# Transformer block on 8 cores: the other half's rows as bf16, the norm vector folded into the latent weights

### What does this kernel compute?

```python
h = rmsnorm(x, attn_norm_g)                 # y = x * rsqrt(mean(x*x) + eps) * g
z = h @ w_in
c_q, c_kv, k_rope, gate_b, gate_c, sc_h = split(z)      # c_kv: 512 columns, k_rope: 64
kv = rmsnorm(c_kv, kv_a_norm_g) @ w_kv_b
k_pe = apply_rope(k_rope, cos, sin)
# attention over all 4096 positions, gated conv3, x += merged @ w_o
# x += conv-FFN(rmsnorm(x)); final rmsnorm
```

### Which lines change?

The other half's rows are now loaded by GpSimd's queue, which converts f32 to bf16 on the way, straight into eight `hX` buffers; nothing multiplies them by g. In its place the rows of `W5` are multiplied by g once (`w5g`): the weights are loaded a second time in f32, in four parts of 1.3 MB into two staging buffers, and VectorE scales them into `W5` while block 4 is worked on. For blocks 5 to 12, VectorE copies the latents out of PSUM (`zx`), ScalarE squares the copies two at a time, VectorE adds up the squares of x (`sum`, in bf16) where GpSimd did, placed behind the latents' copies, and SyncE issues the swaps of the rope key in place of ScalarE. In own blocks the square of the next block's last piece comes after the last query step. The diff, with small helpers and waits cut:

```diff
...
             steps += [("ev", b, m) for m in range(4)]
-            if nxt:
+            if b == 4:
+                steps += [("w5g", 0), ("w5g", 1)]
+            else:
                 steps.append(("prep", b + 1, 0))
             steps += [("q", b, 0), ("ms", b), ("nkv", b), ("rope", b)]
-            if nxt:
+            if b < 4:
                 steps.append(("prep", b + 1, 1))
             steps += [("q", b, 1), ("swap", b), ("qev", b, 0)]
-            if nxt:
+            if b == 4:
+                steps += [("w5g", 2), ("prep", 5, 0), ("sum", 5, 0)]
+            else:
                 steps.append(("prep", b + 1, 2))
             steps += [("q", b, 2), ("qev", b, 1), ("radd", b)]
-            if nxt:
+            if b == 4:
+                steps += [("prep", 5, 1), ("sum", 5, 1)]
+            steps += [("q", b, 3), ("qev", b, 2), ("qev", b, 3)]
+            if b == 4:
+                steps += [("w5g", 3), ("prep", 5, 2), ("sum", 5, 2), ("prep", 5, 3), ("sum", 5, 3)]
+            else:
                 steps.append(("prep", b + 1, 3))
-            steps += [("q", b, 3), ("qev", b, 2), ("qev", b, 3)]
         else:
...
             if nxt:
-                steps.append(("prep", b + 1, 1))
+                steps += [("sum", b + 1, 0), ("prep", b + 1, 1)]
             steps.append(("P", b, 2))
             if nxt:
-                steps.append(("prep", b + 1, 2))
+                steps += [("sum", b + 1, 1), ("prep", b + 1, 2)]
             steps.append(("P", b, 3))
...
             if nxt:
-                steps.append(("prep", b + 1, 3))
+                steps += [("sum", b + 1, 2), ("prep", b + 1, 3), ("sum", b + 1, 3)]
     b = NB - 1
...
     xo = row("xo", [[128, 4, 411]] * 4, F32, Y0, 6592)
-    xx = row("xx", [[128, 4, 256]] * 4, F32, Y0, 4096)
-    hX = row("hX", [[128, 4, 256]] * 4, BF16, Y0 + 16384, 2048)
-    Tk = [at("Tk0", [128, 411], F32, H0 + 66688), at("Tk1", [128, 411], F32, Y0 + 26368)]
-    sbs = at("sbs", [128, 4, 411], BF16, Y0 + 28032)
-    sbx = row("sbx", [[128, 4, 256]] * 2, BF16, Y0 + 28032, 2048)
+    hX = row("hX", [[128, 4, 256]] * 8, BF16, Y0, 2048)
+    stg = [at("stg0", [128, 5, 4, 128], F32, Y0), at("stg1", [128, 5, 4, 128], F32, Y0 + 16384)]
+    sqx2 = at("sqx2", [128, 4, 411], BF16, Y0 + 16384)
+    Tk = [at("Tk0", [128, 411], F32, H0 + 66688), at("Tk1", [128, 411], F32, Y0 + 26624)]
+    sbs = at("sbs", [128, 4, 411], BF16, Y0 + 28288)
+    sbx = row("sbx", [[128, 4, 256]] * 2, BF16, Y0 + 28288, 2048)
     R = at("R", [128, NE], F32, W0)
...
             e.wait_ge(name, V(name, kind, *ev))
+        elif kind == "L" and ev[0] >= 5:
+            e.wait_ge("zx", V("zx", *ev))
         else:
...
             return "xo%d" % i, xo[i]
-        return "xx%d" % j, xx[j]
+        i = 4 + (j + 1) % 4 if b % 2 else j
+        return "xx%d" % i, hX[i]
 
...
         return sbs if BLOCKS[b][0] else sbx[b % 2]
+
+    def sqbuf(b, j):
+        return sqx2 if b > 5 and j % 2 == 1 else sqx
+
+    def summed(b):
+        return ("sa", "sb") if b < 5 else ("xs", "xs")
+
+    def copied(b):
+        return "zc" if b < 5 else "zx"
 
...
                 own, c0, n = BLOCKS[b]
-                e.wait_ge("w5%d" % j, V("w5%d" % j))
-                e.wait_ge("hp", V("hp", b, j))
+                if own:
+                    e.wait_ge("w5%d" % j, V("w5%d" % j))
+                    e.wait_ge("hp", V("hp", b, j))
+                else:
+                    e.wait_ge("hp", V("hp", "w5g", j))
+                    nm, xt = xslot(b, j)
+                    e.wait_ge(nm, V(nm, b, j))
                 for m in range(5):
...
                     for k in range(4):
-                        rhs = hT[:, 4 * j + k, c0:c0 + n] if own else hX[j][:, k, 0:n]
+                        rhs = hT[:, 4 * j + k, c0:c0 + n] if own else xslot(b, j)[1][:, k, 0:n]
                         t = e.op.matmul(ps[bk][:, 0:n], W5[:, j, m, k, :], rhs, start=j == 0 and k == 0,
...
                 freed(e, before)
-                e.wait_ge("sb", V("sb", b, 3))
+                nm = summed(b)[1]
+                e.wait_ge(nm, V(nm, b, 3))
                 for j in range(4):
...
                 e.wait_ge(nm, V(nm, b, j))
-                if (b, j) != (0, 0):
-                    i = PIECES.index((b, j))
-                    e.wait_ge("sa", V("sa", *PIECES[i - 1]))
-                e.op.activation(sqx[:, :, 0:n], xt[:, :, 0:n], AF.Square).then_inc(S("sqx"), tick("sqx", b, j))
+                i = PIECES.index((b, j))
+                if i == 25:
+                    e.wait_ge("hp", V("hp", "w5g", 3))
+                elif i > 0:
+                    o = PIECES[i - (2 if i > 25 else 1)]
+                    e.wait_ge(summed(o[0])[0], V(summed(o[0])[0], *o))
+                e.op.activation(sqbuf(b, j)[:, :, 0:n], xt[:, :, 0:n], AF.Square).then_inc(S("sqx"), tick("sqx", b, j))
             elif s[0] == "ev":
...
                 if b > 0:
-                    nm, w = zfree(b)
-                    e.wait_ge(nm, V(nm, w, m))
+                    if b < 5:
+                        nm, w = zfree(b)
+                        e.wait_ge(nm, V(nm, w, m))
                     e.wait_ge("nps", V("nps", "nq" if BLOCKS[b - 1][0] else "nkv", b - 1))
...
                 e.op.activation(vst[:, 0:n], vst[:, 0:n], AF.Exp, scale=-0.5).then_inc(S("s"), tick("s", kind, b))
-            elif s[0] == "swap":
+            elif s[0] == "swap" and s[1] < 5:
                 b = s[1]
...
                 own, c0, n = BLOCKS[b]
+                if not own:
+                    continue
                 nm, xt = xslot(b, j)
                 e.wait_ge(nm, V(nm, b, j))
-                if b == 5:
-                    e.wait_ge("sqx", V("sqx", 4, 3))
-                if b > 5:
-                    e.wait_ge("lat", V("lat", b - 1, "p", j) if j < 3 else V("lat", b - 1, 4))
                 for k in range(4):
-                    dst = hT[:, 4 * j + k, c0:c0 + n] if own else hX[j][:, k, 0:n]
-                    e.op.tensor_scalar(dst, xt[:, k, 0:n], ctab[:, C_GX + 4 * j + k:C_GX + 4 * j + k + 1], None,
+                    e.op.tensor_scalar(hT[:, 4 * j + k, c0:c0 + n], xt[:, k, 0:n],
+                                       ctab[:, C_GX + 4 * j + k:C_GX + 4 * j + k + 1], None,
                                        ALU.mult, ALU.bypass).then_inc(S("hp"), tick("hp", b, j))
+            elif s[0] == "sum":
+                b, j = s[1:]
+                n = BLOCKS[b][2]
+                sq = sqbuf(b, j)
+                e.wait_ge("sqx", V("sqx", b, j))
+                if (b, j) == (5, 0):
+                    e.wait_ge("sb", V("sb", 4, 3))
+                else:
+                    e.wait_ge("xs", V("xs", *PIECES[4 * b + j - 1]))
+                e.op.tensor_tensor(sa[:, :, 0:n], sq[:, 0:2, 0:n], sq[:, 2:4, 0:n], ALU.add).then_inc(
+                    S("xs"), tick("xs", "a", b, j))
+                e.wait_ge("xs", V("xs", "a", b, j))
+                e.wait_ge("nps", V("nps", "ms", max(b - 2, 4)))
+                e.op.tensor_tensor(sums(b)[:, j, 0:n], sa[:, 0, 0:n], sa[:, 1, 0:n], ALU.add).then_inc(
+                    S("xs"), tick("xs", b, j))
+            elif s[0] == "ev" and s[1] >= 5:
+                b, m = s[1:]
+                n = BLOCKS[b][2]
+                e.wait_ge("lat", V("lat", b, m))
+                if m == 0:
+                    nm, w = zfree(b)
+                    e.wait_ge(nm, V(nm, w, 3))
+                e.op.tensor_copy(zc[:, m, 0:n], ps[A.place[("L", b, m)]][:, 0:n]).then_inc(S("zx"), tick("zx", b, m))
+            elif s[0] == "w5g":
+                j = s[1]
+                nm = "xo2" if j > 0 else "xo0"
+                e.wait_ge(nm, V(nm, "stg", j))
+                e.wait_ge("lat", V("lat", 4, "p", j) if j < 3 else V("lat", 4, 4))
+                for k in range(4):
+                    e.op.tensor_scalar(W5[:, j, :, k, :], stg[j > 0][:, :, k, :],
+                                       ctab[:, C_GX + 4 * j + k:C_GX + 4 * j + k + 1], None,
+                                       ALU.mult, ALU.bypass).then_inc(S("hp"), tick("hp", "w5g", j))
             elif s[0] in ("nkv", "nq"):
...
                 for m in range(4):
-                    e.wait_ge("zc", V("zc", b, m))
+                    e.wait_ge(copied(b), V(copied(b), b, m))
                     dst = (CKO if own else CKX)[:, m, c0:c0 + n]
...
     def pool_1(e):
+        def rows(b, j):
+            nm, xt = xslot(b, j)
+            e.op.dma_start(out=xt[:, :, :], in_=xoth[b - 5, j]).then_inc(S(nm), tick(nm, b, j, by=16))
+
         for j in range(4):
...
                 i = PIECES.index((b, j))
+                if b > 4:
+                    if 5 < b and b + 1 < NB:
+                        e.wait_ge("sqx", V("sqx", b - 1, j))
+                        e.wait_ge("lat", V("lat", b - 1, "p", j) if j < 3 else V("lat", b - 1, 4))
+                        rows(b + 1, j)
+                    continue
                 e.wait_ge("sqx", V("sqx", b, j))
...
```

(48 more changed lines are left out.)

### What did one profiled run look like?

One profiled execution on the slowest core, in us unless ns is written; L12 is line 12 of the kernel. 1 busy time (PEld: TensorE's weight loads), 2 busy tenths in 40 slices (PEclk: granted clock), 3 DMA queues, 4 the chain that ended last, 5 costly groups with the idle time before them and its releaser, 6 DMA issues.

```text
span 3569.6 us, 64401 instructions; the slowest of 8 cores (3562.9 to 3569.6 us)
## 1 busy us (share of the span) xinstructions
PE 3503.4 (98%) x23774; PEld 2087.0 (58%) x23774; DVE 1441.3 (40%) x2456; ACT 1282.3 (36%) x1968; POOL 915.4 (26%) x1079
## 2 busy tenths in 40 slices
PE   7989999999999999999999999999999999999998
PEld 3565555777777777655555554445555544555545
DVE  4693333422223332433544442224444322444436
ACT  4562222566666667522333330003333200233322
POOL 3363333530122222233222220002222100122244
PEclk9999999999999999999999999999999999999999
DMA  7453222000000003466511127961221387251156
GB/s 189 123 168 57 36 43 53 2 8 8 8 8 2 8 2 66 97 149 150 120 36 36 36 37 150 194 151 36 42 42 36 77 194 177 62 95 36 31 147 201
DMA packets 121187, 277.68 MB, mean 78 GB/s; under 512 B 13104, under 2 KB 51504, under 8 KB 114992
## 3 DMA queue, kind: packets, MB, share of 16 engines
q0 software_dynamic: 21312, 99.10, 16.2%
q1 hardware_dynamic: 79056, 138.81, 15.8%
q10 hardware_dynamic: 20512, 35.66, 3.1%
HBM read 303.39 MB, written 67.13 MB: 104 GB/s over the span
## 4 chain that ended last, share of the span: by engine, by line
PE 92%; DMA 2%; DVE 2%; ACT 1%; issue 1%; POOL 1%; SPq 0%; DVEq 0%; ACTq 0%; POOLq 0%
PE psall L1292 34%; PE psall L1304 12%; PE psall L640 9%; PE psall L868 6%; PE psall L849 6%; PE psall L1105 6%; PE psall L851 6%; PE psall L1315 4%; PE psall L403 2%; PE psall L815 2%; PE psall L808 2%; PE psall L822 2%; DMA xo<-xown 1%; ACT sqx L453 1%; POOL sa L571 1%
## 5 line engine op out<-in xcount | busy, mean ns | idle before, releaser
L1292 PE MATMUL psall<-AY,wup 128*128 128x412 bf16 (+1 forms) x5600 | 975.1, 337 | 0.0
L1292 PEld LDWEIGHTS psall<-AY,wup 128*128 128x128 bf16 x5600 | 546.8, 98 | 428.1 <-issue 0.4
L905 ACT ACTIVATE PT<-psall 128x768 bf16<-128x768 f32 (+1 forms) x704 | 556.6, 792 | 294.4 <-PE psall L851 280.0
L1474 POOL TENSOR_TENSOR actT<-tg,tv 128x410 bf16<-128x410 f32 (+1 forms) x220 | 231.8, 1054 | 957.2 <-ACT tg L1338 947.6
L849 PE MATMUL psall<-QN,Kh 128*128 128x384 bf16 (+1 forms) x1536 | 452.3, 308 | 1.5 <-ACT PT L905 0.9
L851 PE MATMUL psall<-QR,KR 128*128 128x384 bf16 (+1 forms) x1536 | 452.2, 308 | 0.0
L1351 ACT ACTIVATE tg<-psall,ctab 128x410 f32<-128x410 f32 (+1 forms) x220 | 152.5, 693 | 822.0 <-PE psall L1292 812.3
L1304 PE MATMUL psall<-actT,wdn 128*128 128x512 bf16 x2048 | 442.4, 379 | 0.0
L868 PE MATMUL psall<-Vh,PT 128*128 128x129 bf16 x4096 | 349.9, 220 | 0.4 <-ACT PT L905 0.4
L1304 PEld LDWEIGHTS psall<-actT,wdn 128*128 128x128 bf16 x2048 | 200.4, 98 | 241.5
L868 PEld LDWEIGHTS psall<-Vh,PT 128*128 128x128 bf16 x4096 | 289.4, 98 | 83.1 <-issue 0.6
(11 more groups left out here) (169 smaller groups left out, 3628.7 us busy)
## 6 DMA issues: line engine op xcount, KB each, us to landing
wup<-wup POOLq DMA_DIRECT2D x35, 1024.0 KB, 9.2
y1d<-rr ACTq DMA_DIRECT2D x128, 256.0 KB, 7.1
rr<-y1d SPq DMA_DIRECT2D x112, 256.0 KB, 5.6
xx<-xoth SPq DMA_DIRECT2D x32, 512.0 KB, 4.8
rr<-x1d SPq DMA_DIRECT2D x64, 256.0 KB, 6.7
wdn<-wdn POOLq DMA_DIRECT2D x32, 512.0 KB, 10.4
out<-x SPq DMA_DIRECT2D x48, 256.0 KB, 4.7
xo<-xown SPq DMA_DIRECT2D x12, 820.0 KB, 7.7
```

Of the source, the lines that this page charges most:

```text
L905: e.op.activation(dst, src, AF.Exp, scale=SCALE).then_inc(S("PT"), tick("PT", h, g, j))
L1292: t = e.op.matmul(ps[bk][:, 0:n + 2], w[:, u, k, :], AY[:, k, t0:t0 + n + 2], start=k == 0, stop=k == 15)
L1474: e.op.tensor_tensor(actT[:, J - js[0], t0:t0 + n], tg[x][:, 0:n], tv[x][:, 0:n], ALU.mult).then_inc(S("actT"), tick("actT", J, g))
```

### What were the times without the change?

| | |
|---|---|
| time, median of 3 runs | 3573.61 us |
| time of the profiled execution | 3571.26 us |
| its span on the slowest core | 3569.6 us |
| TensorE busy over the span | 3503.4 us (98%) |
| TensorE busy, 40 to 160 us (own blocks) | 112.39 of 120 us |
| TensorE busy, 160 to 280 us (last own block's end, other half) | 101.35 of 120 us |
| VectorE busy, 200 to 240 us | 38.39 of 40 us |
| GpSimd busy, 200 to 240 us | 25.12 of 40 us |
| mean share of the DMA engines, 200 to 240 us | 0.65 |

### Faster or slower?

About level: a run takes 0.37% less time than it did.

The changed kernel takes 3563.3 us (median) against 3576.25 us for the kernel before in the same comparison. So taken the two kernels have 3562.9 and 3573.95 us, 11 us apart, and a ratio of 0.9963 (95% interval 0.9952 to 0.9975), or 9 to 17 us less. The profiled execution has a span of 3559.1 us on its slowest core (3569.6 before).

What follows compares the result with a forecast made beforehand. The prediction took TensorE, busy for 98% of the span, to bound the kernel. Idle time 17 us plus own blocks 1 us less staging 11 us made 7 us faster: 3567 us, range 3553 to 3580 us.

Steps and rivals of the forecast that it cites:

- Taking the 16 multiplications by g and GpSimd's additions away lets TensorE set the pace: Other half's blocks, stage 1: VectorE drops to perhaps 9 us a block against TensorE's 10.5 us, so TensorE sets the pace.
- Nearly all the idle time, 2.4 us a block and 17 us in all: Other half's blocks, stage 1: TensorE's idle 2.4 us of each 12.9 us block nearly all goes, 17 us over 7 blocks.
- VectorE gets some 5 us of copies and additions a block in place of 9.4 us of multiplications, and has 9 us of work then: VectorE in the other half's blocks: four copies and eight bf16 additions, some 5 us, replace 9.4 us; perhaps 9 us remain.
- The weights' second load, through one staging buffer, ends about 10 us too late and costs 11 us: Before block 5: parts 2 and 3 load in turn, 8 us each, each scaling 3 to 6 us; cost 11 us.
- Own blocks give back perhaps 1 us: Own blocks of stage 1: a gain of perhaps 1 us, added to the sum.
- The strongest way to the other side: Staging stalls block 5 by 25 us and VectorE's in-order list keeps half the idle time: about 3590 us; no separate chance.
- The 7 us forecast in all: Whole kernel: 17 us of idle time plus 1 us of own blocks less 11 us of staging, 7 us faster.

### Why was the prediction right, and where it was off?

The forecast was 3567 us, within 3553 to 3580, faster by 7 us; measured were 3563.3 us, a ratio of 0.9963 (0.9952 to 0.9975) to the kernel before. The kernels named below are to be compared with 3562.9 us for the changed kernel and 3574 us for the kernel before. The main cause of the measured gain is that the other half's blocks, which were bound by VectorE at 13.1 us each, became bound by TensorE at 9.61 us: from the sum matmuls of the first of them to those of the last it was 86.0 us before and 65.7 after. VectorE had been the bound because one of its multiplications took 589 ns with GpSimd's additions beside them and not 349 ns as without. The staging, that is the second load of the weights through two buffers and their scaling by g, took 14 us back between the last own block and the first of the other half.

- *Taking the 16 multiplications by g and GpSimd's additions away lets TensorE set the pace.* Right: between 220 and 240 us TensorE is busy 20.00 of 20 us. But one of the two removals would have been enough for most of it: with the multiplication kept in f32 and only GpSimd's sums cut to a few columns the blocks took 10.3 us and the kernel 3556.3 us, and with the multiplication gone and the sums on GpSimd again they took 10.1 us and the kernel 3559.2 us. What cost the time was that the two ran at once: 589 ns on average for one multiplication in the kernel before, 349 ns with the additions cut; and in the kernel before itself 341 ns for those that met nothing of GpSimd's, 630 ns for the others. The Trainium skill, "SBUF — State Buffer", under "Who interferes with whom", says that a VectorE operation in a two-port mode or with two SBUF inputs contends for a shared port pair with a GpSimd operation that reads SBUF, and one with at most one SBUF input outside those modes does not contend with GpSimd. The traces agree in both halves: the latents' scaling with two SBUF inputs takes 480 ns without and 691 or 1048 ns with GpSimd's additions beside it, the copy out of PSUM 418 and 416 ns.
- *Nearly all the idle time, 2.4 us a block and 17 us in all.* The mechanism was right and the term too small: it was 3.4 us for each of the six whole blocks between the first and the last sums, and 20.3 in all. The forecast kept TensorE's busy time of the old blocks, 10.5 us, at 122 ns a matmul. But part of that time hung on the pauses and went with them: in the kernel before, a block at the full granted clock had 60 matmuls in a row at 112 ns each, and 20 beside the two waits at 143 ns each. A stretch at half the granted clock added the rest, 3.4 us of the 55 that were read. Without pauses the granted clock stayed at 1.00 between 205 and 255 us and every matmul took 111 ns.
- *VectorE gets some 5 us of copies and additions a block in place of 9.4 us of multiplications, and has 9 us of work then.* Right: 4 copies at 0.418 and 4 pairs of additions at 0.435 and 0.311 are 4.7 us. The 9 us were too many: 15.03 us busy in 20 us make 7.2 us of a 9.61 us block, because what stayed became shorter as well.
- *The weights' second load, through one staging buffer, ends about 10 us too late and costs 11 us.* The mechanism was right and the size short by 3 us: the passage into block 5 grew by 14 us. The load of part 2 took 12.45 us where 8 were allowed, the DMA engines being 0.87 busy with five row loads beside it; that of part 3 took 6.86, and a scaling 2.4 us (four operations of 0.60) where 3 to 6 were allowed, so two errors of the working met. The 3 us come from the own blocks, which sent TensorE there 4 us sooner: with their old order put back the passage grew by 11.2 us, as forecast. With the loads of parts 2 and 3 left out the passage was 28.2 us instead of 39.6; with no staging at all 25.3 us, and the kernel took 3547.5 us.
- *Own blocks give back perhaps 1 us.* Right as to the end, though the step gave no reason and the size in the blocks was 4 us. Placing the last square later ended 4 us of waits for evictions between 80 and 160 us (80.0 busy of 80 against 76.0). With the old place put back the kernel took 3562.2 us, the same within its interval: TensorE came 4.5 us later and the passage was 3 us shorter.
- *The strongest way to the other side* had a stall of 25 us and half the idle time kept. Neither came: the stall was 14 us, and in the later blocks the idle time went entirely.
- The 7 us forecast in all come short of the 10 us by which the first conv matmul moved (275.3 to 265.0) and of the 9 to 17 us by the ratio. The errors of the blocks (3 too little) and of the staging (3 too little) cancel, and what is left is the own blocks, 4.1 against 1. That the sum came out so near is in part luck: three terms were each 3 us short, one of them with the other sign.

Open is how much of the 14 us is the clock. On the profiled core it was granted at 0.50, the lower of its two levels (1.2 GHz), from 176.4 to 186.4 and from 196.7 to 203.5 us, each stretch beginning within a wait. The first stretch lies in the shadow of VectorE's list, for which TensorE then waited 5.6 us; in the second the first 16 matmuls of block 6 took 3.57 us, 223 ns each. At 111 ns each they would take 1.8 us less, which is an estimate of the clock's share; no run took it apart.

### What carries over to other kernels?

When one engine is full and its operations are longer than the same ones elsewhere in the trace, look for what runs beside them first: here leaving out most of GpSimd's additions (which is a test and no kernel to use) gave the old kernel at least as much as this rewrite of the data path did, so of two colliding loads only one need be taken away. A load moved onto another engine is moved into that engine's list: the complete sums on VectorE, with one buffer for the squares, made the kernel before 13 us slower while no engine was full. Time won ahead of a wait for something that is not ready is spent in that wait: of the 4 us of the own blocks 1 was left. A one-off preparation hidden behind earlier work needs all its transfers in a row to fit there; two of them through one buffer cost 11 us of the 24 that the change had won.

### What did the runs show of the hardware?

- One VectorE multiplication of 128x256 f32 to bf16 took 341 ns where nothing of GpSimd's ran beside it and 630 ns otherwise, 589 ns on average with GpSimd busy for 63% of the time; one with two f32 inputs of the same width 480 ns alone, 691 ns on average in that mix, and 1048 ns where GpSimd was busy for 91% of the time. Operations of VectorE with an operand in PSUM stayed at 416 to 422 ns in all of them.
- The other direction as well: with only 16 elements a partition, the 44 of GpSimd's additions that met no multiplication or scaling of VectorE took 223 ns each, the 93 that did took 824 ns, and the longest 2.9 us (between 205 and 260 us, all cores).
- A load of 1.3 MB in f32 took 6.9 us, 8.6 us with three row loads through GpSimd's queue issued beside it, and 12.5 us behind five more. Those row loads, which convert f32 to bf16 and write 256 KB, landed 5.7 us after their issue (median), the first eight of them, beside the weights, 13.6 us; issuing one kept GpSimd for 0.54 us.
- ScalarE squares 1024 columns in 1.05 us from bf16 and 1.07 us from f32: the narrower rows did not make it faster.
